# Recurrence levels one to four in 32x32 tiles of the array, four per head, in place of two of 64x64

## The diff under test

In levels 1 to 4 the blocks that are joined are at most 32 tokens wide when done, so the matrices of a 64-token half are themselves two diagonal 32x32 blocks. The change multiplies these alone: for k below 5 each head has four matmuls on 32 partitions into 32 partitions, where it had two on 64 into 64. The columns of the moving operand stay 64 (L964) and 32 (L985). Level 5 and level 6, the copies, the subtractions and the masks stay as they are.

```diff
--- before.py
+++ after.py
@@ -67,6 +67,7 @@
 LEVELS = 7
 HF = 64
 SIDES = (slice(0, HF), slice(HF, 2 * HF))
+QUARTERS = tuple(slice(32 * i, 32 * i + 32) for i in range(4))
 
 
 U0, V0, Q0, K0, VB0, R0, CK0, CV0, PCOLS = 0, 512, 1024, 1792, 2560, 3328, 3840, 4352, 4864
@@ -952,6 +953,7 @@
                         close_bank(b, mm)
                     for k in range(1, LEVELS):
                         N = Nl[k % 2]
+                        tiles = QUARTERS if k < 5 else SIDES
                         pe.wait_ge(n_ready, g * (LEVELS - 1) + k)
                         for h in range(2):
                             pe.wait_ge(xi_ready, g * 2 * (LEVELS - 1) + 2 * (k - 1) + h + 1)
@@ -959,7 +961,7 @@
                             open_bank(b)
                             for i in range(4):
                                 hh = 4 * h + i
-                                for rows in SIDES[0:1] if k == LEVELS - 1 else SIDES:
+                                for rows in SIDES[0:1] if k == LEVELS - 1 else tiles:
                                     outs = SIDES[1] if k == LEVELS - 1 else rows
                                     mm = pe.matmul(PS[outs, b, i * HF:(i + 1) * HF], N[rows, hh, outs], X[rows, hh, :],
                                                    start=True, stop=True)
@@ -980,9 +982,10 @@
                                 open_bank(b)
                                 for i in range(4):
                                     hh = 4 * h + i
-                                    for rows in SIDES:
+                                    for rows in tiles:
+                                        cols = slice(rows.start % HF, rows.start % HF + rows.stop - rows.start)
                                         o = PS[rows, b, i * SIDE_COLS:(i + 1) * SIDE_COLS]
-                                        mm = pe.matmul(o.rearrange("p (a r) -> p a r", r=2 ** k), l[rows, hh, :],
+                                        mm = pe.matmul(o.rearrange("p (a r) -> p a r", r=2 ** k), l[rows, hh, cols],
                                                        side_of(r[rows, hh, :], k, side), start=True, stop=True)
                                 close_bank(b, mm)
```

## The computation

```python
def step(state, inp):
    r_t, w_t, k_t, v_t, kk_t, a_t = inp
    sa = jnp.einsum('bhvk,bhk->bhv', state, -kk_t)
    state = (state * w_t[:, :, None, :] + sa[..., None] * (kk_t * a_t)[:, :, None, :]
             + v_t[..., None] * k_t[:, :, None, :])
    return state, jnp.einsum('bhvk,bhk->bhv', state, r_t)
...
_, y = lax.scan(step, state0, xs)
```

## Baseline

| | |
|---|---|
| median of 3 runs | 1428.93 us (1425.59 to 1440.43) |
| the profiled execution | 1427.08 us, span 1425.3 us |
| PE busy | 1346.8 us (94%) |
| DVE, ACT, POOL busy | 946.7, 841.9, 448.7 us |
| L985 PE, x1280 | 41.1 us busy, 3% of the chain that ended last |
| L964 PE, x704 | 27.7 us busy, 1% of the chain that ended last |
| L1744 DVE on 128x128, x96 | 34.1 us busy, 3% of the chain that ended last |

### One profiled run, no edit

How to read it: one execution, slowest core, us unless ns; L and a number is a source line. 1 busy time by engine, 2 the same in 40 slices (tenths; PEclk the granted TensorE clock), 3 DMA queues, 4 the chain that set the end, 5 groups by cost and what they waited for, 6 DMA issues and landing times.

```text
span 1425.3 us, 22982 instructions
## 1 busy us (share of the span) xinstructions
PE 1346.8 (94%) x8268; PEld 1076.9 (76%) x8268; DVE 946.7 (66%) x1394; ACT 841.9 (59%) x1034; POOL 448.7 (31%) x198
## 2 busy tenths in 40 slices
PE   6998989999989999999899989999999899999996
PEld 5677878767868787878675768787778687878785
DVE  6385564331479999999781945544224799999997
ACT  6443226554568788777753422265644687878775
POOL 6456455438600000000073663564376000000000
PEclk9999999999999999999999999999999999999999
DMA  9327203324749999999643161043158599999992
GB/s 317 139 84 211 65 32 126 100 78 163 280 158 383 362 374 331 377 328 366 224 140 133 59 195 62 32 136 109 63 174 274 176 383 334 384 316 378 329 371 105
DMA packets 149194, 308.30 MB, mean 216 GB/s; under 512 B 15572, under 2 KB 20924, under 8 KB 148976
## 3 DMA queue, kind: packets, MB, share of 16 engines
q1 hardware_dynamic: 147408, 300.83, 60.2%
q0 software_dynamic: 1696, 6.29, 1.3%
HBM read 303.42 MB, written 3.67 MB: 215 GB/s over the span
## 4 chain that ended last, share of the span: by engine, by line
PE 78%; DVE 8%; ACT 4%; POOL 4%; issue 4%; DMA 1%; DVEq 0%; ACTq 0%; SPq 0%
PE PS L1292 12%; PE PS L1294 11%; PE PS L1293 11%; PE PS L818 9%; PE PS L820 8%; PE PS L819 8%; POOL wl L720 3%; PE PS L985 3%; DVE arena L1744 3%; PE PS L779 2%; PE PS L855 2%; ACT wh L1415 1%; PE PS L1074 1%; PE PS L964 1%; DVE wl L2167 1%
## 5 line engine op out<-in xcount | busy, mean ns | idle before, releaser
L720 POOL TENSOR_TENSOR wl<-ring,wh 128x1024 fp32r<-128x1024 f32 x160 | 386.7, 2429 | 350.9 <-ACT wh L1415 350.7
L1415 ACT ACTIVATE wh<-ring 128x1024 fp32r<-128x1024 f32 x160 | 169.2, 1060 | 192.3 <-PE PS L820 169.3
L2167 DVE TENSOR_TENSOR wl<-proj,wh 128x1024 fp32r<-128x1024 f32 x192 | 228.4, 1222 | 32.8 <-ACT wh L1616 27.8
L2167 DVE TENSOR_TENSOR wl<-ring,wh 128x1024 fp32r<-128x1024 f32 x192 | 231.1, 1222 | 19.4 <-ACT wh L1616 16.2
L818 PE MATMUL PS<-wh,hTh 128*128 128x512 f32 (+1 forms) x576 | 233.3, 405 | 7.7 <-ACTq L1340 4.9
L1616 ACT ACTIVATE wh<-ring 128x1024 fp32r<-128x1024 f32 x192 | 202.3, 1061 | 64.7 <-PE PS L1294 64.7
L1616 ACT ACTIVATE wh<-proj 128x1024 fp32r<-128x1024 f32 x192 | 199.6, 1059 | 49.1 <-PE PS L1294 41.8
L820 PE MATMUL PS<-wh,hTl 128*128 128x512 f32 (+1 forms) x576 | 223.1, 387 | 0.0
L819 PE MATMUL PS<-wl,hTh 128*128 128x512 f32 (+1 forms) x576 | 223.0, 387 | 0.0
L1292 PE MATMUL PS<-wh,hTh 128*128 128x512 f32 x512 | 203.7, 398 | 3.2 <-DVE wl L2167 3.0
L1294 PE MATMUL PS<-wh,hTl 128*128 128x512 f32 x512 | 200.0, 391 | 0.0
(11 more groups left out here) (281 smaller groups left out, 2054.8 us busy)
## 6 DMA issues: line engine op xcount, KB each, us to landing
proj<-in_expert_w_up SPq DMA_DIRECT2D x56, 1024.0 KB, 7.8
ring<-in_expert_w_gate SPq DMA_DIRECT2D x48, 1024.0 KB, 7.9
ring<-in_expert_w_down SPq DMA_DIRECT2D x40, 1024.0 KB, 7.6
ring<-in_w_in SPq DMA_DIRECT2D x36, 1024.0 KB, 5.2
ring<-in_w_gate SPq DMA_DIRECT2D x24, 1024.0 KB, 5.2
proj<-in_expert_w_down SPq DMA_DIRECT2D x24, 1024.0 KB, 8.1
proj<-in_expert_w_gate SPq DMA_DIRECT2D x16, 1024.0 KB, 7.7
ring<-in_w_out SPq DMA_DIRECT2D x8, 1024.0 KB, 5.2
```

Source lines behind the costliest of these rows:

```text
L720: pool.tensor_tensor(wl[:, p % HL, :], ring[:, slot, i * PIECE:(i + 1) * PIECE], wh[:, p % HL, :].bitcast(F32), ALU.subtract).then_inc(lo_ ...
L1415: act.activation(wh[:, p % HL, :], ring[:, slot, i * PIECE:(i + 1) * PIECE], ACT.Copy)\
L2167: return dve.tensor_tensor(pieces_of(wl[:, w, :], q), raw_piece(ex_, i, q), pieces_of(wh[:, w, :].bitcast(F32), q), ALU.subtract)
```

## Measured

Change in run time: +4.2%.

| | before | after |
|---|---|---|
| median | 1430.74 us (4 runs, 1425.59 to 1440.43) | 1489.63 us (4 runs, 1484.05 to 1496.73) |
| span of the profiled execution | 1425.3 us | 1494.9 us |
| mean granted clock of that execution | 0.992 | 0.945 |
| instructions in the trace | 22982 | 26054 |

The ratio is 1.042, with a 95% interval of 1.038 to 1.047: 59 us slower.

A forecast was written before the change was run, and what follows sets the result against it. The prediction took TensorE to bound the levels: 192 records at 17 ns plus 0.2 us for the copy, 3.5 us a level in place of 3.15, so 5.6 us more over 16 levels. It forecast 1434 us, range 1414 to 1475 us.

The forecast's parts named there:

- A level of the kernel before has 96 records: Levels 1 to 4 in each of four chunks: the change doubles both rounds, 192 records a level in place of 96.
- TensorE bounds the levels of the kernel before: One level takes 3.15 us on TensorE; VectorE's four subtractions, 2.1 us, hide under it.
- all that is added lies on the path that sets the end: The added records of 16 levels all lie on the path that sets the end; no instruction is removed.
- the tiles, and not the issue, set the pace before: Rounds of a level: 30 and 32 ns a record with two tiles, 67 ns with one, so tiles set the pace.
- the 10 to 15 ns that the prediction named as possible: Pace a record in four narrow tiles; VectorE then takes over, a level falls to about 2.4 us, 12 us less in all.
- I take a pace of about 17 ns as likeliest: Changed levels: 192 records at 17 ns, 3.3 us, plus 0.2 us for the copy; 5.6 us more over 16 levels.
- the sum: The forecast's total over 16 changed levels: 3.5 us a level in place of 3.15, hanging on the pace a record.
- The prediction's counter-case: Strongest way to slower: issue floor of 30 ns whatever the tile, 46 us more, 1475 us; slower by over 1% had 0.40.

## Looking back

### Why the prediction was wrong

**The steps of the prediction that held.** A level of the kernel before has 96 records, each a weight load with its matmul, and the changed one 192. That TensorE bounds the levels of the kernel before, and that all that is added lies on the path that sets the end, held. So did the reading that with two tiles in use at 32 ns a record and one at 67 ns the tiles, and not the issue, set the pace before: the four narrow tiles ran at 15 ns a record in the first round and 10 ns in the second at full clock, the 10 to 15 ns that the prediction named as possible. Had they always had their instructions at 2.4 GHz, a level would have been shorter than before: the first level of the second chunk took 4.0 us with a gap of 1.2 us in it, so 2.8 us without it, and the same level before took 3.3 us.

**The step that failed: "I take a pace of about 17 ns as likeliest", 192 x 17 ns a level, so 5.6 us more in all.** The pace of a record while it runs is not what the sum needed. Instructions come to TensorE in packets of 256, one in 3.5 to 3.8 us in the first chunk while it consumes them this fast, and 3.6 us / 128 is 28 ns for a load and a matmul together. The kernel before was just under that, with 96 records in 3.15 us, 33 ns each, and the profile shows only one piece of 0.34 us without a releaser in its first four levels. At 192 records a level supply asks 5.4 us, and levels 1 to 4 of the first chunk went from 12.9 to 19.9 us (less than 4 x 5.4, as some 144 records were there before the first gap). With two of each head's four narrow matmuls left out, and so the old count, the gaps vanished (0.4 us in place of 15.4 us over two chunks). With the first round alone in narrow tiles, 128 records a level, the four levels took 1.7 us more where 28 ns a record gives 1.8. With each matmul of the kernel before issued twice in its 64x64 tile, and so the doubled count, the kernel took 1470.5 us, 43 us more than the kernel before. The prediction's counter-case, a floor of 30 ns at the issue, 46 us more and 1475 us, thus had nearly the right price for the count in 64x64 tiles, with another mechanism: the floor lies in the delivery of instructions, not in issuing them.

The Trainium skill, "Runtime: NRT & Kernel Launch", section "Instruction fetch mechanics", has the engines refilled in 16 KiB blocks of 256 instructions. The trace agrees: 12 more packets for 3072 more instructions. The same section says that crossing a block boundary is "mostly hidden"; in this kernel's levels it was not, with waits of 0.64 to 1.61 us at the boundaries in the first chunk, and here the measurement decides.

**The term that was missing: the clock.** The sum had all of TensorE at 2.4 GHz. In the changed kernel the granted clock falls to 0.50, 1.2 GHz, during level 1 of the first chunk, after some 4 us of narrow matmuls with a gap of 1.6 us, and it is back at 1.00 only at about 182 us, some 37 us later and far behind the levels (0.93 over the stretch from 138.3 to 145 us, 0.50 from 145 to 178, 0.55 from 178 to 182, 1.00 from there). There TensorE works on what was not changed: levels 5 and 6 took 9.9 us in place of 5.4, of which one gap is 1.2 us, and the stretch to the next chunk 24.3 in place of 19.1. With half of the narrow matmuls, and masks that make all their products zero, TensorE was busy for 12.9 of 13.7 us, had no gaps, and the clock fell all the same; the kernel took 1457.5 us, 30 us more than before, and lost nearly all of it after the levels. With each matmul issued twice in its 64x64 tile it didn't fall. With two full-array matmuls a level added to the changed kernel it stayed at 1.00 through the first chunk's four levels with TensorE idle for 7.3 of 23.3 us, so idle time by itself isn't what brought it down; its mean over the execution was 0.97 to 0.98, and 0.98 with four, in place of 0.95. With four the kernel was no slower, by the ratios to the kernel before some 7 us faster (1.037 against 1.042, with overlapping intervals), though it did 40 us more of TensorE work. So in these runs the clock fell where the matmuls were in 32x32 tiles on the array's diagonal, however busy TensorE was by the time they span; it stayed up under as many in 64x64 tiles, and mostly stayed up where full-array matmuls lay between the narrow ones.

**The main cause, with its numbers.** The change costs 59 us, about half of it because TensorE waits for instructions whose number was doubled, and half because its clock falls to 1.2 GHz. In the first chunk of the profiled executions it is 16.7 us: about 8 us by the supply of instructions (7.0 in levels 1 to 4, and a gap of 1.2 us in level 5) and about 8.5 us by the clock (3.3 in the rest of levels 5 and 6, 5.2 behind them). Over all four chunks levels 1 to 4 took 31.8 us more, levels 5 and 6 16.3 us more, and all else some 21.5 us more, of 69.6 us between these two executions. Within levels 1 to 4 the two can't be parted exactly, since a slower array also fills time in which instructions were awaited. Alone, the doubled count cost 43 us (in 64x64 tiles, which need somewhat more than supply does) and the narrow tiles at the old count 30 us (with products that are all zero).

What stays open: why a packet of 256 instructions comes no oftener than every 3.5 to 3.8 us though the DMA queues are nearly empty. In the first chunk of the changed kernel each starts 1.1 to 1.3 us after TensorE's last restart, takes 1.0 to 1.4 us, and TensorE restarts 1.3 to 1.4 us after its end, which reads as a round trip that one packet at a time makes, asked for when the block before it is begun. No run changed any of its parts, so this is not shown. What it is of narrow tiles that brings the clock down is not shown either.

### What to carry to other kernels

Count instructions per microsecond before splitting small matmuls further: here TensorE was supplied with 256 per 3.6 us, and the levels, which already used most of that, gained nothing from quicker tiles that need twice as many. The signs of this limit are "issue" gaps in the midst of a round, behind equal numbers of instructions, and the packets of the instruction queue in their rhythm. Then look at the granted clock of the stage and of what follows it: this stage in small tiles handed its half clock on to the dense work behind it, and that was about half of the price.

### What was not expected of the hardware

- Instructions came to TensorE at 16 KB per 3.5 to 3.8 us (3.5 to 4.2 us in the second chunk), about 14 ns an instruction, even with the DMA queues nearly idle.
- Four 32x32 tiles in turn ran fp32 records at 10 ns each (32 columns moved, 32 of weights) and 15 ns (64 moved), against 30 and 32 ns for two 64x64 tiles.
- With half of the narrow matmuls, and products that are all zero, the granted clock halved with TensorE busy 94% of the time (12.93 of 13.69 us), and took until well behind the narrow stage to come back: in the stretch after the levels its mean was still 0.77 over 24 us of work that before ran at 1.00.
- With two full-array matmuls a level between the narrow ones it stayed at 1.00 over the first chunk's four levels with TensorE busy for only 69% of them (15.97 of 23.28 us).
- Its fall is not fixed: with only the first round narrow, executions of the same kernel had a mean clock of 0.975 to 0.990 and took 1456 to 1435 us.
